# Keeping a tile's norm and rotation for the next job with products, in the first attention of a two-block transformer

**Profiler page.** How to read it: one execution, slowest core, us unless ns; L and a number is a source line. 1 busy time by engine, 2 the same in 40 slices (tenths; PEclk the granted TensorE clock), 3 DMA queues, 4 the chain that set the end, 5 groups by cost and what they waited for, 6 DMA issues and landing times. The chain is left out here.

```text
span 2731.2 us, 38769 instructions
## 1 busy us (share of the span) xinstructions
PE 2599.1 (95%) x15062; PEld 2188.5 (80%) x15062; DVE 1539.2 (56%) x2378; ACT 1091.1 (40%) x1988; POOL 997.5 (37%) x547
## 2 busy tenths in 40 slices
PE   7998999999999899998999999999899998899998
PEld 5776788888888767777888888888788887788887
DVE  5544233787766356567656555555767767622224
ACT  5453433523323455555211212235555555522223
POOL 4345534556544322223333323341222122444444
PEclk9999999999999999999999999999999999999999
DMA  8634123354452100010433433311111211132222
GB/s 311 235 128 153 58 86 103 131 178 161 154 168 88 32 24 24 24 40 29 154 108 108 139 109 121 119 62 55 39 47 55 70 45 35 62 98 96 97 96 77
DMA packets 81461, 267.79 MB, mean 98 GB/s; under 512 B 8704, under 2 KB 16512, under 8 KB 81280
## 3 DMA queue, kind: packets, MB, share of 16 engines
q1 hardware_dynamic: 78944, 259.68, 28.6%
q10 hardware_dynamic: 2048, 4.33, 0.5%
q0 software_dynamic: 288, 1.31, 0.1%
HBM read 260.57 MB, written 4.72 MB: 97 GB/s over the span
## 5 line engine op out<-in xcount | busy, mean ns | idle before, releaser
L2276 POOL TENSOR_TENSOR SLO<-RAW,SHI 128x1024 fp32r<-128x1024 f32 (+1 forms) x290 | 717.0, 2475 | 1056.2 <-ACT SHI L2105 1056.2
L2105 ACT ACTIVATE SHI<-RAW 128x1024 fp32r<-128x1024 f32 (+1 forms) x334 | 345.0, 1037 | 937.5 <-PE PS L2542 934.9
L2540 PE MATMUL PS<-HLh,SHI 128*128 128x512 f32 (+1 forms) x1800 | 703.2, 391 | 7.8 <-DVE HLl L2345 4.7
L2541 PE MATMUL PS<-HLl,SHI 128*128 128x512 f32 (+1 forms) x1800 | 680.7, 378 | 0.0
L2542 PE MATMUL PS<-HLh,SLO 128*128 128x512 f32 (+1 forms) x1800 | 680.4, 378 | 0.0
L2540 PEld LDWEIGHTS PS<-HLh,SHI 128*128 128x128 f32 x1800 | 342.6, 190 | 78.3 <-issue 17.5
L2542 PEld LDWEIGHTS PS<-HLh,SLO 128*128 128x128 f32 x1800 | 342.2, 190 | 63.5
L2541 PEld LDWEIGHTS PS<-HLl,SHI 128*128 128x128 f32 x1800 | 343.3, 191 | 61.1 <-issue 5.6
L2540 PE MATMUL PS<-hh,SHI 128*128 128x512 f32 (+1 forms) x1024 | 365.5, 357 | 3.1 <-POOL hl L2295 2.1
L2542 PE MATMUL PS<-hh,SLO 128*128 128x512 f32 (+1 forms) x1024 | 356.5, 348 | 0.0
L2541 PE MATMUL PS<-hl,SHI 128*128 128x512 f32 (+1 forms) x1024 | 354.9, 347 | 0.0
(11 more groups left out here) (264 smaller groups left out, 3878.0 us busy)
## 6 DMA issues: line engine op xcount, KB each, us to landing
RAW<-in_k_w SPq DMA_DIRECT2D x318, 512.0 KB, 3.5
ADA<-in_k_w SPq DMA_DIRECT2D x132, 512.0 KB, 4.3
early<-in_k_w SPq DMA_DIRECT2D x12, 512.0 KB, 15.2
RAW<-in_k_w SPq DMA_DIRECT2D x16, 256.0 KB, 2.7
XL<-in_xT SPq DMA_DIRECT2D x4, 512.0 KB, 8.2
bi<-in_k_bias SPq DMA_DIRECT2D x16, 128.0 KB, 3.9
out<-XL SPq DMA_DIRECT2D x16, 128.0 KB, 1.8
bi<-in_k_bias SPq DMA_DIRECT2D x8, 192.0 KB, 2.8
```

The costliest lines, as they stand in the source:

```text
L2105: eng.activation(u.hi, u.w, ACT.Copy).then_inc(S["a_hi"], 1)
L2276: eng.tensor_tensor(u.lo, u.w, u.hi.bitcast(F32), ALU.subtract).then_inc(S["g_lo"], 1)
L2540: eng.matmul(st.out, lh, rh, start=st.first and j == 0, stop=False)
L2541: eng.matmul(st.out, lh, rl, start=False, stop=False)
```

**Old kernel.**

- time, median of 3: 2734.46 us (2733.83 to 2734.96)
- the profiled execution: its time, its span: 2733.0 us, 2731.2 us
- mean granted TensorE clock: 0.986
- TensorE busy: 2599.1 us, 95%
- VectorE busy: 1539.2 us, 56%
- ScalarE busy: 1091.1 us, 40%
- GpSimd busy: 997.5 us, 37%
- TensorE busy from 0 to 60 us: 43.20 us
- from 60 to 260 us: 179.89 us
- from 260 to 360 us: 98.06 us

**Task.**

```python
h = rms_norm(x, g_norm1[l]) * (1.0 + sc1) + sh1
proj = h @ w_in[l]
qa, ka, va, qb, kb, vb, gates = jnp.split(proj, split_at, axis=-1)
qa = rms_norm(qa.reshape(b, s, NA_HEADS, HEAD_DIM), g_qa[l])
ka = rms_norm(ka.reshape(b, s, NA_HEADS, HEAD_DIM), g_ka[l])
o_a = neighbourhood_attention(qa, ka, va, rpb[l])
qb = partial_rotary(rms_norm(qb.reshape(b, s, DIL_HEADS, HEAD_DIM), g_qb[l]), pos)
kb = partial_rotary(rms_norm(kb.reshape(b, s, DIL_HEADS, HEAD_DIM), g_kb[l]), pos)
for g, (win, dil) in enumerate(DIL_CONFIGS):
    ...
    o_g, lse_g = dilated_window_attention(qb[:, :, sl], kb[:, :, sl], vb[:, :, sl], win, dil)
...
merged = gate_a * (o_a @ w_proj_a[l]) + gate_b * (o_b @ w_proj_b[l])
x = x + gt1 * (merged @ w_o[l])
```

**Change tried.**

`pipelined` takes a new argument, `shared`, which is set for the first attention alone. With it, a job that took no step with products leaves the tail of the tile before it as it is, so that the tail goes on beside the next job that has them. And where a job waits, the sequence first yields "pause", which `weave` treats like a wait (the other sequence is tried), and then takes one step of the tail. No arithmetic, tile or load is changed, only the order in which instructions are written.

```diff
     def weave(*pairs):
...
         while left:
-            known = len(emitted)
+            known, paused = len(emitted), False
             for p in sorted(left, key=lambda q: q[2]):
                 before = work[0]
                 got = next(p[0], "end")
-                if got == "wait":
+                if got in ("wait", "pause"):
                     p[3] = True
+                    paused |= got == "pause"
                     continue
...
             else:
-                assert len(emitted) > known, "every sequence waits for another"
+                assert paused or len(emitted) > known, "every sequence waits for another"
...
     def bgz(main, every=4):
         i = 0
         for got in main:
-            if got == "wait":
+            if got in ("wait", "pause"):
                 yield got
                 continue
...
-    def pipelined(jobs):
+    def pipelined(jobs, shared=False):
 
         tail = iter(())
         for job in jobs:
+            steps = 0
             while True:
                 try:
                     got = next(job)
...
                 if got == "wait":
+                    if shared:
+                        yield "pause"
                     yield next(tail, "wait")
                 else:
+                    steps += 1
                     next(tail, None)
                     yield
-            yield from tail
-            tail = new
+            if steps or not shared:
+                yield from tail
+                tail = new
         yield from tail
...
-    weave((attention(heads, W, first_out), 0.6), (bgz(pipelined(dense)), 1.0))
+    weave((attention(heads, W, first_out), 0.6), (bgz(pipelined(dense, True)), 1.0))
```

**Forecast.** TensorE was taken as the limit from the first products to the end of the first attention. Waits of 12.8 us plus 3 us of clock minus 2 us gave about 14 us, so 2720.5 us, range 2711 to 2731.

**Effect.** Change in run time: -0.56%.

The changed kernel took 2719.45 us (median of 4, 2718.05 to 2721.66) beside 2734.71 us for the kernel before: a ratio of 0.9944, 95% interval 0.9932 to 0.9956, so 15 us less. The profiled execution took 2718.8 us with a span of 2717.0 us.

A forecast was written before the change was run, and what follows sets the result against it.

The forecast's parts named there:

- Waits come off the end one for one: First attention: the waits lie on TensorE, followed by work full from 260 us on, so 12.8 us come off the end.
- the two long rotation waits of the dilated half: Last two tiles of the first dilated half: TensorE's rotations wait 6.4 us for the normed tile, all counted as gained.
- the wait for the last rotated key: Scores waiting for the rotated key: 2.3 us counted as not gained, since only one chunk still follows the rotation.
- 12.8 us of waits: TensorE in the first attention: norms 4.1 us, scores waiting for a normed key tile 2.3 us, two rotations 6.4 us.
- a deduction of 2 us: Second normed tile: 2 us given back because VectorE would still work on a late modulation tile before it.
- what was estimated as 3 us: TensorE's clock over the two rotations: 3 us gained, from matmuls of 0.63 us instead of 0.39.
- The way to the other side: Keys announced a product later, so last rounds lack products and wait for ScalarE and VectorE: about 2742 us; slower 0.06.

**Why the prediction was right.**

**The main cause.** The kernel became 15 us faster (2734.71 to 2719.45 us, ratio 0.9944) because TensorE, which works in one fixed order, no longer comes to a norm, a rotation or a score before its tile is ready, with the exception of one score (told below). A tail that was run out at once when a job without products followed now has chunks of products between its steps. Before, norms waited 4.8 us for ScalarE's squares between 45 and 360 us, two rotations 6.4 us for the normed tile, two grid scores 2.3 us; in the changed kernel none of these is left. Row of the first, before:

```profile
PE PS L2548 <- ACT f L2128: 4.8, 7, 0.7
```

The first product behind the first attention starts 13.4 us earlier, at 336.01 instead of 349.38 us, and the span is 14.2 us shorter. Counted from the last product ahead of anything reordered, which the changed kernel's profiled execution reached 1.9 us later, the attention is 15.3 us shorter.

**Waits come off the end one for one.** The prediction took each wait off the time at its length. Nothing was lost again later: behind 260 us TensorE is as full as before (98.06 and 98.05 us busy of 100), and after the attention only 0.8 us of difference arise. But a wait cost more than the length that the trace lists. A norm in the kernel before, then one in the changed kernel, each with the product ahead of it and the one behind it:

```profile
86.51 0.39 PE L2542 MATMUL PS<-HLh,SLO 128*128 128x512 f32 x1
87.59 1.13 PE L2548 MATMUL PS<-f,CONST 128*128 128x512 f32 x2 [0.69 <-ACT f L2128]
88.15 0.80 PE L2540 MATMUL PS<-HLh,SHI 128*128 128x512 f32 x1
...
90.27 0.39 PE L2548 MATMUL PS<-HLh,SLO 128*128 128x512 f32 x1
90.50 1.02 PE L2554 MATMUL PS<-f,CONST 128*128 128x512 f32 x2
90.95 0.80 PE L2546 MATMUL PS<-HLh,SHI 128*128 128x512 f32 x1
```

From product to product it is 1.64 us before and 0.68 us after, so the wait of 0.69 us cost 0.96 us.

**Which half brings it.** The prediction gave most to the two long rotation waits of the dilated half. Measured alone, the rule in the grid half, with waits of 0.7 and 1.2 us, took the time to 0.9957 of before (0.9944 to 0.9969), in the dilated half to 0.9978 (0.9968 to 0.9987). So the small waits were the larger share, and the long ones brought less than their length, because the wait for the last rotated key (below) gave part of it back. An estimate from the traces accounts for both halves nearly in full. The clock's column is TensorE's busy time from 60 to 360 us, weighted by the share of the full clock that it lacked (5.3 us before, 1.8 us in the changed kernel); the third column gives each norm wait that went (seven, five, two) the 0.27 us that it cost beyond its length:

| less than before, us | listed waits | low clock | norm waits beyond their length | sum | measured, from the last product ahead of the change to the merge |
|---|---|---|---|---|---|
| the whole change | 10.1 | 3.5 | 1.9 | 15.5 | 15.3 |
| the grid half alone | 7.0 | 2.0 | 1.4 | 10.4 | 10.2 |
| the dilated half alone | 3.2 | 1.6 | 0.5 | 5.3 | 4.7 |

Not all of the grid half's 7.0 us are its own: one rotation wait of the other half also shrank from 4.2 to 2.2 us there.

**The wait for the last rotated key.** Here a term of the sum failed. The prediction kept it at 2.3 us; it became 7.05 us. TensorE no longer stands still, so two rotations and two weight splits reach GpSimd within 14.9 us (219.22 to 234.07 us) and fill it; the last key is rotated late, and TensorE waits. Shown by one run: with two of those splits made by VectorE the wait fell to 3.15 us and the kernel took 2713.75 us (0.9922 of before). Of the 3.9 us that went with them about 3.1 us are the key's standing in GpSimd's queue, and about 0.9 us its first step, drawn out beside VectorE's work (2.24 instead of 1.30 us). That 3.15 us stay and not 2.3 is likely due to the clock: before, three of the six matmuls ahead of these scores took 0.63 us each where 0.39 us is usual, at a granted 0.50, so TensorE came to the scores later; no run tried this by itself. And it is a loss of its own: with the first dilated round started one product later, nothing waits there and the kernel took 2712.89 us (0.9917). The Trainium skill ("PSUM — Partial Sum Buffer", section "Engine vs sequencer instructions") says that GpSimd's queue is strictly first in, first out; the trace agrees, as the key's rotation, whose input was ready at 225.7 us, starts only at 228.78 us behind a split of 2.35 us.

**Sizes that made up for it.** The prediction counted 12.8 us of waits from 60 to 260 us; over the whole attention those that went were 13.5 us. It took 2 us off because a late modulation tile would still hold VectorE before a normed tile; this came to nothing, as no rotation waits in the changed kernel. The clock gave back about what was estimated as 3 us: the granted clock from 200 to 260 us rose from 0.89 to 0.94, and weighted by TensorE's work it is 3.5 us. The new long wait has a fall of its own; with the round started later the clock stays at 1.00. Smaller waits that the sum did not name fell by 1.4 us, and the norm waits cost 1.9 us beyond their length. So the total of 2720.5 us was close partly by luck: a loss of 4.8 us that was not foreseen was met by a deduction of 2 us that was not needed and by 3.3 us of gains that were not counted.

**The way to the other side.** The strongest case for a slower kernel was that the rounds would start later and the last ones lose the products beside them. It did not happen: even with the first dilated round put off by two products more, the kernel took 2712.46 us (0.9914), and the last rounds' waits for their transposed tiles stay at 2.0 us.

**What did nothing.** The other part of the change, giving up the turn at each wait, leaves the order of the instructions of every engine as it is.

**What to carry to other kernels.**

Where work is written in one fixed order, look for short helper matmuls right behind the product they depend on; their small waits, counted together, can be worth more than the one long wait that catches the eye. When a wait of the busiest engine is removed, ask at once which other engine now gets its work closer together, and read that engine's queue for the next consumer: here the wait for GpSimd grew by 4.8 us. A consumer that starts one job later can cost nothing and remove the whole wait, if the rounds have products beside them to spare. And before two traces are compared by their times, look whether they started alike: here 1.9 us of difference lay ahead of the change.

**What the runs showed of the hardware.**

Elementwise work of VectorE and GpSimd stretched each other. In the changed kernel GpSimd's product with the rotation table took 2.24 us at 228.78 us and 1.29 us at 222.54 us, and VectorE's modulation tile took 3.10 us beside the split of 2.35 us that takes GpSimd from 226.47 to 228.82 us, but 1.27 us at 219.07 us. Timeline of VectorE in the changed kernel:

```profile
219.07 1.27 DVE L2361 CUSTOM_DVE_ANT_0 ADA<-c,ADA,COL 128x1024 f32<-128x1024 f32 x1
...
226.81 3.10 DVE L2361 CUSTOM_DVE_ANT_0 ADA<-c,ADA,COL 128x1024 f32<-128x1024 f32 x1
```

The slow tile ends at 229.91 us, about 1.1 us after the split, and the slow GpSimd product 1.1 us after the tile: each looks like a short run that began when the other ended. It goes the other way round where VectorE came first: GpSimd's split that starts at 219.22 us, 0.15 us after the start of VectorE's quick tile, took 3.35 us and not 2.35. The Trainium skill ("SBUF — State Buffer", section "SBUF: two separate sides") says that a VectorE instruction with two inputs in SBUF and a GpSimd instruction that reads SBUF share a pair of ports under an exclusive lock, which the one that starts first holds for its whole instruction. These rows agree with it, and no run here tried it by itself. A split took VectorE 1.22 us, in the kernel with two of them moved there, where GpSimd needs 2.35 us.

TensorE's clock fell late in the long wait, not at its start, and was still at the lower of its two levels (a granted 0.50, 1.2 GHz) when the work went on. Stretches of 2 us in the changed kernel:

```profile
228.00:230.00 2.00, 0.00 (x0) 1.00 0.02 6
230.00:232.00 2.00, 0.00 (x0) 0.70 0.81 299
232.00:234.00 2.00, 0.00 (x0) 0.50 0.90 264
234.00:236.00 2.00, 1.88 (x6) 0.50 0.54 217
```

So the wait of 7.05 us also made the first scores slow: 2.93 us for twelve matmuls, where they took 1.57 us at 1.00 with the round started one product later.
